# A hybrid Mamba-2 / attention layer: the token's norm factor moved behind the projections, x, B and C projected with activations stationary

## The chip, the cores and the metric

The kernel runs on one core of one Trainium2 chip. Every time is device microseconds (us) of that core for one execution of the whole layer; the metric is the median over runs.

## The reference, cut to what matters

```
h = rms_norm(x, mix_norm_w)                      # per token: x * rsqrt(mean(x*x)) * w
z, xbc, dt_raw, q, k, v, g_ssm, g_att = split(h @ w_in)
xbc = silu(causal_depthwise_conv(xbc, conv_w, conv_b))      # 4 taps along the tokens
xs, Bm, Cm = split(xbc)
dt = softplus(dt_raw + dt_bias)
y = ssd_chunked(xs, dt, A, Bm, Cm) + d_skip * xs            # 8 groups of 8 heads
y = group_norm(y * silu(z)) @ w_ssm_proj
o = diff_attention(q, k, v) @ w_attn_proj                   # 16 heads, q and k normed and rotated
x = x + (sigmoid(g_ssm) * y + sigmoid(g_att) * o) @ w_out
x = x + swiglu(rms_norm(x, ffn_norm_w))
```

There are 256 tokens of 2048 features, all in float32. `rms_norm` multiplies a token's row by one number, so `(x * r * w) @ W` is `r * ((x * w) @ W)`.

## The kernel before, in words

All weights, 385 MB, are streamed through a ring of four slots (`w_raw`, `w_hi`, `w_lo`) in **units** of 256 x 512 floats. For each unit SP issues one DMA (`load`, L301), ScalarE (ACT in the views) rounds it to `w_hi` (`split_hi`, L402), VectorE (DVE) subtracts to get `w_lo` (`split_lo`, L733), and TensorE (PE) multiplies three products hi*hi, hi*lo and lo*hi into PSUM. Eight units make a **chunk**: all 2048 input features against 512 columns. Sums alternate between two PSUM tiles, `acc[0]` and `acc[1]`; four more banks, `side`, serve everything else.

A unit is multiplied in one of two forms. `rows_unit` (L1280) holds 128 tokens of the activations stationary and moves 512 weight columns: 12 matmuls, tokens on partitions in the result. `cols_unit` (L1292) holds 128 weight columns stationary and moves the 256 tokens: 24 matmuls, channels on partitions, which is the layout that the convolution along the tokens wants. Before, `cols_unit` makes x (8 chunks), B and C (4 chunks); all else is `rows_unit`.

The order is written out by hand, one program for each engine. Each walks the same units `u` 0 to 7 of a chunk, and small work is hung on certain `u`. ScalarE and VectorE are four units ahead in the ring (`LEAD`), and `split_hi` waits until the slot's last reader is done. So **step u of ScalarE or VectorE begins when PE has finished its own unit u of the same chunk**, and whatever stands at a step stands behind that step's split. PE runs `between(u)` after its unit u.

The stages that the change touches:

- Start: x is loaded in two DMAs, squared on ScalarE (L422), the factor made on GpSimd (POOL), x scaled on VectorE (L753), transposed on PE (L1335), multiplied by the norm weight and split into `h_hi`, `h_lo`. All weight vectors are transposed in one go first (L1330). `keep_warm` (L1321) issues matmuls on ones.
- q and k, 8 chunks, then v, 4: `chunk_squares` (L443), `qk_chunk` (L807).
- B and C, then the attention gate, 4 chunks each, with two heads of attention hung on every chunk (`heads_between`, L1420).
- Attention output projection, 4 chunks (L1497): the convolution of B and C (L538, L975) and the steps that make dt (`dt_logits`, L946; `steps_of_dt`, L953) are hung on it.
- Eight groups, each an **x chunk** and a **z chunk** (L1571 to L1575). Behind the x chunk ScalarE and VectorE convolve the sums in `acc[0]` (L587, L1034). In the z chunk ScalarE makes silu of the result at step 1 (L613) and the decays at steps 2 and 3 (`exps`, L592), PE transposes the result after its unit 4 (L1560 to L1568, waits for `xs_ready`), and VectorE scales it at step 5 (L1065).

Softplus, the attention proper, the state-space products and everything from `w_ssm_proj` on are the same in both kernels.

Of the kernel before, what the change touches and what calls it, by code (L numbers as in the profile page):

```python
# [28 lines left out]
ALU = mybir.AluOpType  # L29
# [3 lines left out]
P = 128  # L33
# [25 lines left out]
WARM_START, WARM_TILE, WARM_UNIT = 24, 4, 8  # L59
# [25 lines left out]
R_BIAS, R_MIX = 0, XBC // P  # L85
R_FFN, R_SSM = R_MIX + KD, R_MIX + 2 * KD
# [51 lines left out]
def layer(nc, x, mix_norm_w, w_in, conv_w, conv_b, dt_bias, a_log, d_skip, ssm_norm_w, w_ssm_proj,  # L138
# [3 lines left out]
    with ctx:  # L142
# [44 lines left out]
        bc_raw = at("bc_raw", 135, [P, 2 * G, T])  # L187
# [31 lines left out]
        acs_b = at("acs_b", 179, [P, 2, HG // 2, T])  # L219
        conv_x = at("conv_x", 191, [P, CT, T])  # L220
# [34 lines left out]
        x_in = [sem(f"x_in{t}") for t in range(TT)]  # L255
        dve_step, pool_step = sem("dve_step"), sem("pool_step")
        ss_ready, rstd_ready = sem("ss_ready"), sem("rstd_ready")
        x_normed, side_T, side_hi, side_lo = sem("x_normed"), sem("side_T"), sem("side_hi"), sem("side_lo")
# [4 lines left out]
        sq_read = sem("sq_read")  # L263
        bc_first, bc_conv, bc_ready = sem("bc_first"), sem("bc_conv"), sem("bc_ready")
# [33 lines left out]
        def _(sp):  # L298
# [16 lines left out]
            for t in range(TT):  # L315
                sp.dma_start(x_row[:, t], x[0, t * P:(t + 1) * P, :]).then_inc(x_in[t], 16)
            for j in range(2):
                sp.dma_start(rows[0:R_CONV, j], conv_rows[j * R_CONV:(j + 1) * R_CONV, :]).then_inc(rows_in, 16)
            for first, last, vector in ((R_BIAS, R_MIX, conv_b), (R_MIX, R_FFN, mix_norm_w), (R_FFN, R_SSM, ffn_norm_w),
                                        (R_SSM, R_SUB, ssm_norm_w), (R_SUB, R_ALL, subln_w)):  # L320
                sp.dma_start(rows[first:last, 2], vector[0].rearrange("(m p) -> m p", p=P)).then_inc(rows_in, 16)  # L321
# [70 lines left out]
        def _(act):  # L392
            unit = Tally()
# [1298 lines left out]
```

## Time and profile before

| what | value |
|---|---|
| median of 3 runs | 2109.38 us (2109.18 to 2109.55) |
| the profiled execution | 2109.88 us, its span 2108.2 us |
| granted TensorE clock, mean | 0.999 |
| PE busy | 2100.5 us |
| VectorE / ScalarE / GpSimd busy | 1241.6 / 1011.8 / 136.1 us |
| read from HBM | 387.24 MB, 185 GB/s over the span |

The profile shows one execution. The span is from the first to the last instruction, and the profiled execution's own time is 1.7 us more. Busy time counts an instruction from its start to its end; matmuls overlap, so durations of single matmuls are not their cost. The cost of a stretch of matmuls is read from the chain of work that ended last, in which each piece is given with its start and length. An entry `[1.90 <-DMA rows]` at the end of a row says that the engine was idle for 1.90 us before it, and what ended the wait.

### The profile page before, as it was taken

To read this page: it belongs to the slowest core of one execution; us is meant where nothing else is said; L and a number is where in the kernel's file an instruction comes from. 1 tells how busy PE (TensorE), PEld (TensorE's weight loads), DVE (VectorE), ACT (ScalarE), POOL (GpSimd) and SP (SyncE) were. 2 spreads that over 40 slices of the span, in tenths; PEclk is the share of its full clock that TensorE was granted. 3 is DMA by queue.
4 is the path that set the end of the run, shared out by engine and by line. 5 is a ranking of instruction groups with operands and counts; after the bars stand their busy time and mean duration, and the time that the engine had idled before them with its cause. 6 is when DMAs were issued, how large, how long until landed. Compare 5 with 4: busy or idle time off the path is not lost.

```text
span 2108.2 us, 30108 instructions
## 1 busy us (share of the span) xinstructions
PE 2100.5 (100%) x10853; PEld 1787.6 (85%) x10853; DVE 1241.6 (59%) x1397; ACT 1011.8 (48%) x1286; POOL 136.1 (6%) x165
## 2 busy tenths in 40 slices
PE   9999999999999999999999999999999999999999
PEld 8888899878899999999888888888888888888887
DVE  6677456665867777777664555554544455444443
ACT  5444445554556555555654433454444444434332
POOL 1111000000012222222000000000000000000000
PEclk9999999999999999999999999999999999999999
DMA  6666665554565655555676655566666666656664
GB/s 217 209 189 196 194 198 160 169 153 148 192 206 177 185 182 185 179 179 179 180 231 194 193 188 190 183 189 190 189 189 189 189 189 188 190 190 201 201 197 140
DMA packets 206329, 394.60 MB, mean 187 GB/s; under 512 B 15601, under 2 KB 20386, under 8 KB 205746
## 3 DMA queue, kind: packets, MB, share of 16 engines
q1 hardware_dynamic: 203778, 385.00, 60.0%
q0 software_dynamic: 2336, 8.46, 1.3%
q8 instruction: 45, 0.74, 0.1%
q14 instruction: 26, 0.21, 0.0%
q10 hardware_dynamic: 144, 0.20, 0.0%
HBM read 387.24 MB, written 2.16 MB: 185 GB/s over the span
## 4 chain that ended last, share of the span: by engine, by line
PE 99%; DMA 0%; SPq 0%; DVE 0%; issue 0%; ACT 0%; DVEq 0%; ACTq 0%
PE acc L1288 80%; PE acc L1302 13%; PE side L1318 2%; PE side L1516 1%; PE side L1392 1%; PE side L1522 0%; PE side L1465 0%; DMA rows<-in_subln_w 0%; PE side L1387 0%; PE side L1407 0%; PE side L1408 0%; PE side L1409 0%; PE side L1556 0%; PE side L1557 0%; SPq L321 0%; PE acc L1324 0%
## 5 line engine op out<-in xcount | busy, mean ns | idle before, releaser
L738 DVE TENSOR_TENSOR w_lo<-w_raw,w_hi 128x1024 fp32r<-128x1024 f32 x712 | 908.9, 1282 | 779.7 <-ACT w_hi L409 776.5
L409 ACT ACTIVATE w_hi<-w_raw 128x1024 fp32r<-128x1024 f32 x712 | 751.8, 1059 | 1010.5 <-PE acc L1288 855.9
L1288 PE MATMUL acc<-w_hi,h_hi 128*128 128x512 f32 x896 | 354.6, 396 | 0.3 <-DVE w_lo L738 0.2
L1288 PE MATMUL acc<-w_hi,h_lo 128*128 128x512 f32 x896 | 349.4, 390 | 0.0
L1288 PE MATMUL acc<-w_lo,h_hi 128*128 128x512 f32 x896 | 349.1, 390 | 0.0
L1288 PE MATMUL acc<-w_hi,x2T_hi 128*128 128x512 f32 x704 | 275.1, 391 | 0.0
L1288 PE MATMUL acc<-w_hi,x2T_lo 128*128 128x512 f32 x704 | 274.2, 389 | 0.0
L1288 PE MATMUL acc<-w_lo,x2T_hi 128*128 128x512 f32 x704 | 274.0, 389 | 0.0
L1302 PE MATMUL acc<-h_hi,w_hi 128*128 128x256 f32 x768 | 223.4, 291 | 0.0
L1302 PE MATMUL acc<-h_hi,w_lo 128*128 128x256 f32 x768 | 217.4, 283 | 0.0
L1302 PE MATMUL acc<-h_lo,w_hi 128*128 128x256 f32 x768 | 217.3, 283 | 0.0
L1288 PEld LDWEIGHTS acc<-w_hi,h_lo 128*128 128x128 f32 x896 | 168.2, 188 | 35.5
L1288 PEld LDWEIGHTS acc<-w_hi,h_hi 128*128 128x128 f32 x896 | 168.4, 188 | 35.2 <-issue 2.2
L1288 PEld LDWEIGHTS acc<-w_lo,h_hi 128*128 128x128 f32 x896 | 168.5, 188 | 33.3 <-issue 0.2
L1288 PEld LDWEIGHTS acc<-w_hi,x2T_lo 128*128 128x128 f32 x704 | 132.2, 188 | 27.6
L1288 PEld LDWEIGHTS acc<-w_lo,x2T_hi 128*128 128x128 f32 x704 | 132.2, 188 | 27.1
L1288 PEld LDWEIGHTS acc<-w_hi,x2T_hi 128*128 128x128 f32 x704 | 132.2, 188 | 27.0
L1302 PEld LDWEIGHTS acc<-h_hi,w_hi 128*128 128x128 f32 x768 | 147.1, 192 | 3.6 <-issue 3.3
L1302 PEld LDWEIGHTS acc<-h_lo,w_hi 128*128 128x128 f32 x768 | 147.3, 192 | 2.0 <-issue 1.7
L1302 PEld LDWEIGHTS acc<-h_hi,w_lo 128*128 128x128 f32 x768 | 147.1, 192 | 0.0
L1288 PE MATMUL acc<-w_hi,a_hi 128*128 128x512 f32 x352 | 137.1, 389 | 0.0
L1288 PE MATMUL acc<-w_lo,a_hi 128*128 128x512 f32 x352 | 137.0, 389 | 0.0
(224 smaller groups left out, 2337.4 us busy)
## 6 DMA issues: line engine op xcount, KB each, us to landing
w_raw<-in_w_in SPq DMA_DIRECT2D x320, 512.0 KB, 4.4
w_raw<-in_w_ffn_gate SPq DMA_DIRECT2D x88, 512.0 KB, 3.6
w_raw<-in_w_ffn_up SPq DMA_DIRECT2D x88, 512.0 KB, 3.6
w_raw<-in_w_ffn_down SPq DMA_DIRECT2D x88, 512.0 KB, 3.9
w_raw<-in_w_ssm_proj SPq DMA_DIRECT2D x64, 512.0 KB, 3.6
w_raw<-in_w_attn_proj SPq DMA_DIRECT2D x32, 512.0 KB, 3.6
w_raw<-in_w_out SPq DMA_DIRECT2D x32, 512.0 KB, 3.6
acs_b<-acs_scratch POOLq DMA_DIRECT2D x16, 512.0 KB, 6.3
```

The source lines that it names most:

```text
L409: nc.scalar.activation(w_hi[:, r], w_raw[:, r], ACT.Copy).then_inc(hi_ready, 1)
L738: nc.vector.tensor_tensor(w_lo[:, r], w_raw[:, r], w_hi[:, r].bitcast(F32), ALU.subtract).then_inc(lo_ready, 1)
L1288: done = nc.tensor.matmul(acc[p][:, t], a[:, k0 + kk, cut], w[:, r, kk], start=first and kk == n == 0, stop=last and kk == UK - 1 and n == 2)
L1302: done = nc.tensor.matmul(out_at, w[:, r, kk, cut], a[:, k0 + kk], start=first and kk == n == 0 and c % 2 == 0, stop=last and kk == UK - 1 ...
L1318: return nc.tensor.transpose(out_at, in_, ident)
L1392: last = nc.tensor.matmul(side[:, 1 + m, first:first + width], qkT[half, 0, q * P:(q + 1) * P], qkT[half, 1, 0:width], start=False, stop=q ...
L1516: nc.tensor.matmul(side[:, t, cut], decay[:, h, t], xdt[:, t, cut], start=True, stop=True)
```

## The change

- x, B and C are made by `rows_unit` too; `cols_unit` is gone. Their sums lie with tokens on partitions and are transposed back on PE: B and C from `bc_row`, 8 transposes after unit 1 of each chunk of the attention projection (`bc_columns`), the first of them behind a wait for `dt_u`; x from `x_proj`, 8 transposes into `acc[0]` after unit 0 of the z chunk.
- The convolution starts from these transposes. For B and C it moves one step later, to steps 2 to 4. For x it moves from the end of the x chunk into the z chunk: first taps on ScalarE at step 1, the other taps on VectorE at steps 1 and 2, silu on ScalarE from step 1 to step 3, between the two halves of `exps`. `acc[0]` is freed at step 2 of the z chunk.
- `dt_logits` moves from step 2 to step 1 of its chunk.
- The token's factor is no longer multiplied into x. `h_hi` and `h_lo` come straight from x; the factor is applied where sums leave PSUM, as the scale of ScalarE's copies, each now two instructions of 512 columns for one of 1024, in `dt_logits`, and for q and k by one more multiplication on GpSimd.
- Start: x comes in four quarters between the first weights; the squares move to steps 2 and 3 of the first chunk; only `mix_norm_w` is transposed ahead, the other vectors after unit 6 of the first chunk (`vector_columns`), copied by ScalarE at step 7 (`cols_ready`, for which PE waits ahead of the second chunk, as before); their DMAs and those of the small tables are issued behind the fifth and sixth weight; fewer matmuls on ones.

The diff, cut to its core:

```diff
-WARM_START, WARM_TILE, WARM_UNIT = 24, 4, 8
+WARM_START, WARM_TILE, WARM_UNIT = 14, 4, 3
...
+            def quarter(q):
+                cut = slice(q * CW, (q + 1) * CW)
+                sp.dma_start(x_row[:, :, cut], x[0, :, cut].rearrange("(t p) d -> p t d", p=P)).then_inc(x_in[q], 16)
...
             for c in range(4):
                 for u in range(UPC):
+                    if c == 0 and u < 2:
+                        quarter(u)
                     load(w_in, u * UK, COL_Q + c * CW)
                     if c == 0 and u == RING - 1:
+                        quarter(2)
+                        quarter(3)
+                    if c == 0 and u == RING:
                         vectors = (dt_bias, a_log, d_skip, q_norm_w, k_norm_w, lambda_q1, lambda_k1, lambda_q2, lambda_k2)
...
+                    if c == 0 and u == RING + 1:
+                        for j in range(2):
+                            sp.dma_start(rows[0:R_CONV, j], conv_rows[j * R_CONV:(j + 1) * R_CONV, :]).then_inc(rows_in, 16)
+                        for first, last, vector in ((R_BIAS, R_FFN, conv_b), (R_FFN, R_SSM, ffn_norm_w),
+                                                    (R_SSM, R_SUB, ssm_norm_w), (R_SUB, R_ALL, subln_w)):
+                            sp.dma_start(rows[first:last, 2], vector[0].rearrange("(m p) -> m p", p=P)).then_inc(rows_in, 16)
...
+                    if head and u in (2, 3):
+                        t = u - 2
+                        for q in range(4):
+                            act.wait_ge(x_in[q], 16)
+                        nc.scalar.activation(qk[:, 0, 8 * t:8 * t + 8], x_row[:, t].rearrange("p (a b c) -> p a b c", a=8, b=2),
+                                             ACT.Square, accum_out=x_ss[:, t:t + 1]).then_inc(ss_ready, 1)
+                    if head and u == UPC - 1:
+                        act.wait_ge(rows_T, 1)
+                        nc.scalar.activation(taps[:].rearrange("p j m -> p (j m)"), acc[1][:, 0, 0:2 * R_CONV], ACT.Copy).then_inc(cols_ready, 1)
+                        nc.scalar.activation(cols[:, R_BIAS:R_ALL], acc[1][:, 0, 2 * R_CONV + R_BIAS:2 * R_CONV + R_ALL],
+                                             ACT.Copy).then_inc(cols_ready, 1)
...
+                for t in range(TT):
+                    last = nc.scalar.activation(sq[:, t], acc[c][:, t], ACT.Square, scale=x_rstd[:, t:t + 1])
+                last.then_inc(sq_read, 1)
...
                 for c in range(2):
                     chunk_with_heads(i * 4 + 2 * c)
-                    nc.scalar.activation(bc_raw[:, bass.ds(i * (2 * CT) + c * CT, CT)], sums(c), ACT.Copy).then_inc(acc_free[c], 1)
+                    for t in range(TT):
...
-                    if u == 0:
+                    if u == 2:
+                        act.wait_ge(bc_T, c + 1)
                         for n in range(CT):
...
-                for n in range(CT):
-                    last = conv_first_taps(sums(0)[:, n], g * CT, conv_x[:, n], n)
-                    if n % 2:
-                        last.then_inc(conv_first, 1)
+                for t in range(TT):
+                    last = nc.scalar.activation(x_proj[:, t], acc[0][:, t], ACT.Copy, scale=x_rstd[:, t:t + 1])
+                last.then_inc(x_rows_ready, 1)
...
-                        act.wait_ge(conv_done, g + 1)
-                        nc.scalar.activation(conv_x[:], conv_x[:], ACT.Silu).then_inc(xs_ready, 1)
+                        act.wait_ge(x_T, g + 1)
+                        for n in range(CT):
+                            last = conv_first_taps(sums(0)[:, n], g * CT, conv_x[:, n], n)
+                        last.then_inc(conv_first, 1)
                     if u == 2:
                         exps(g, 0, head)
                     if u == 3:
+                        act.wait_ge(conv_done, g + 1)
+                        nc.scalar.activation(conv_x[:], conv_x[:], ACT.Silu).then_inc(xs_ready, 1)
                         exps(g, 1, head)
                     if u == 5:
...
             nc.vector.memset(ones[:], 1.0).then_inc(ones_ready, 1)
-            for t in range(TT):
...
             def dt_logits():
-                by_tile = "p (t h) -> p t h"
                 dve.wait_ge(dt_sum, 1)
-                link(nc.vector.tensor_tensor(v.rearrange(by_tile, h=HS), side[:, 2, 0:TT * HS].rearrange(by_tile, h=HS),
-                                             dt_bias_b[:].unsqueeze(1).broadcast_to([P, TT, HS]), ALU.add))
+                for t in range(TT):
+                    last = nc.vector.scalar_tensor_tensor(out=v[:, t * HS:(t + 1) * HS], in0=side[:, 2, t * HS:(t + 1) * HS],
+                                                          scalar=x_rstd[:, t:t + 1], in1=dt_bias_b[:], op0=ALU.mult, op1=ALU.add)
+                link(last)
                 nc.vector.scalar_tensor_tensor(out=mag, in0=v, scalar=-1.0, in1=v, op0=ALU.mult, op1=ALU.min).then_inc(dt_u, 1)
...
                     split_lo()
-                    if 1 <= u < TAPS:
-                        if u == 1:
+                    if c == 0 and u == 1:
+                        dt_logits()
+                    if 2 <= u <= TAPS:
+                        back = u - 1
+                        if back == 1:
                             dve.wait_ge(bc_first, c + 1)
                         for n in range(CT):
-                            last = conv_other_taps(bc_raw[:, c * CT + n], c * CT + DI // P, bc[:, c * CT + n], n, u)
-                        if u < TAPS - 1:
+                            last = conv_other_taps(side_columns()[:, n], c * CT + DI // P, bc[:, c * CT + n], n, back)
+                        if back < TAPS - 1:
                             link(last)
                         else:
                             last.then_inc(bc_conv, 1)
-                    if c == 0 and u == 2:
-                        dt_logits()
...
                             tail_gated(g - 1)
                         if u == 6:
                             tail_normed(g - 1)
...
-                            last = conv_other_taps(sums(0)[:, n], g * CT, conv_x[:, n], n, back)
-                        if back < TAPS - 1:
-                            link(last)
...
-                dve.wait_ge(conv_done, g + 1)
-                nc.vector.sem_inc(acc_free[0], 1)
+            def conv_taps(g, back):
+                for n in range(CT):
+                    last = conv_other_taps(sums(0)[:, n], g * CT, conv_x[:, n], n, back)
+                if back < TAPS - 1:
+                    link(last)
+                else:
+                    last.then_inc(conv_done, 1)
...
                         tail_transposed(g - 1)
+                    if u == 1:
+                        dve.wait_ge(conv_first, g + 1)
+                        conv_taps(g, 1)
+                        conv_taps(g, 2)
+                    if u == 2:
+                        conv_taps(g, 3)
+                        dve.wait_ge(conv_done, g + 1)
+                        nc.vector.sem_inc(acc_free[0], 1)
                     if u == 3:
...
...
+            pe.wait_ge(mix_in, 16)
+            nc.tensor.transpose(acc[1][:, 1, 0:KD], rows[R_MIX:R_BIAS, 2], ident[0:KD, 0:KD]).then_inc(mix_T, 1)
...
+            def vector_columns():
+                pe.wait_ge(rows_in, 6 * 16)
+                nc.tensor.transpose(acc[1][:, 0, 0:R_CONV], rows[0:R_CONV, 0], ident[0:R_CONV, 0:R_CONV])
...
-            pe.wait_ge(x_normed, TT + 1)
+                pe.wait_ge(x_in[q], 16)
+                for b in (2 * q, 2 * q + 1):
+                    h_columns(b, 0)
+                    h_columns(b, 1).then_inc(side_T, 1)
...
                 if u + 4 < KD // 2:
+                    pe.wait_ge(x_in[(u + 4) // 2], 16)
                     h_columns(u + 4, 0)
                     h_columns(u + 4, 1).then_inc(side_T, 1)
+                if u == UPC - 2:
+                    vector_columns()
...
-                        chunk((cols_unit, rows_unit)[n], c, h_hi, h_lo, between=heads_between(i * 4 + (8 * n + 2 * c)))
+                        chunk(c, h_hi, h_lo, between=heads_between(i * 4 + (8 * n + 2 * c)))
...
+            def bc_columns(c):
+                if c == 0:
+                    pe.wait_ge(dt_u, 1)
+                    pe.wait_ge(o_sums, NA + STARTED)
+                else:
+                    pe.wait_ge(bc_conv, c)
+                to_columns(bc_row, c * CW).then_inc(bc_T, 1)
...
+            def branch_between(c):
+                def between(u):
+                    if c == 0 and u == 0:
+                        dt_rows()
+                    if u == 1:
+                        bc_columns(c)
+                    if c == 0 and u == UPC - 2:
...
+                        pe.wait_ge(x_rows_ready, g + 1)
+                        for n in range(CT):
+                            for t in range(TT):
+                                at_col = (n % 2) * T + t * P
+                                last = transpose(acc[0][:, n // 2, at_col:at_col + P], x_proj[:, t, n * P:(n + 1) * P])
+                        last.then_inc(x_T, 1)
```

How the instructions stand on ScalarE in the first z chunk, steps 0 to 3 (`conv_x` is the convolved x, `decay` the decays), before:

```order
L409 ACTIVATE w_hi<-w_raw 128x1024 [waits mm_done,raw_in1]
L610 ACTIVATE cb<-side 128x384 [waits cb_sum]
L613 ACT_TABLE_LOAD
L613 ACTIVATE conv_x<-conv_x 128x1024 [waits conv_done]
L409 ACTIVATE w_hi<-w_raw 128x1024 [waits mm_done,raw_in2]
L601 ACT_TABLE_LOAD
L601 ACTIVATE decay<-acs_b,neg_acs 128x128 [waits acs_masked]
L601 ACTIVATE decay<-acs_b,neg_acs 128x128 x7
```

and on ScalarE in the same place of the changed kernel, from step 1 on:

```order
L421 ACTIVATE w_hi<-w_raw 128x1024 [waits mm_done,raw_in1]
L642 ACTIVATE cb<-side 128x384 [waits cb_sum]
L500 ACTIVATE conv_x<-acc,cols,taps 128x256 [waits x_T]
L500 ACTIVATE conv_x<-acc,cols,taps 128x256 x3
L421 ACTIVATE w_hi<-w_raw 128x1024 [waits mm_done,raw_in2]
L633 ACTIVATE decay<-acs_b,neg_acs 128x128 [waits acs_masked]
L633 ACTIVATE decay<-acs_b,neg_acs 128x128 x7
L421 ACTIVATE w_hi<-w_raw 128x1024 [waits mm_done,raw_in3]
L652 ACT_TABLE_LOAD
L652 ACTIVATE conv_x<-conv_x 128x1024 [waits conv_done]
L633 ACT_TABLE_LOAD
```

The first taps came in from the x chunk, silu went from step 1 to step 3, behind the first half of the decays, and it has a table load on each side. In the other seven groups the first half of the decays has a table load ahead of it too, in both kernels.

VectorE in the same z chunk of the changed kernel, from the chunk's splits on (before, the twelve taps stood ahead of step 0):

```order
L888 SCALAR_TENSOR_TENSOR conv_x<-acc,taps,conv_x 128x255 [waits conv_first]
L888 SCALAR_TENSOR_TENSOR conv_x<-acc,taps,conv_x 128x255 x3
L888 SCALAR_TENSOR_TENSOR conv_x<-acc,taps,conv_x 128x254 [waits dve_step]
L888 SCALAR_TENSOR_TENSOR conv_x<-acc,taps,conv_x 128x254 x3
L778 TENSOR_TENSOR w_lo<-w_raw,w_hi 128x1024 [waits hi_ready,dve_step]
L888 SCALAR_TENSOR_TENSOR conv_x<-acc,taps,conv_x 128x253 x4
L778 TENSOR_TENSOR w_lo<-w_raw,w_hi 128x1024 [waits conv_done,hi_ready]
```

Eight taps stand behind the split of step 1 (in all groups but this first one with the transposed y, `yT`, between them), and the last four behind the split of step 2.

VectorE at the head of the attention projection of the changed kernel (`soft` holds dt's logits; L990 sets `dt_u`):

```order
L778 TENSOR_TENSOR w_lo<-w_raw,w_hi 128x1024 [waits hi_ready] x2
L987 SCALAR_TENSOR_TENSOR soft<-side,small,dt_bias_b 128x64 [waits dt_sum]
L987 SCALAR_TENSOR_TENSOR soft<-side,small,dt_bias_b 128x64
L990 SCALAR_TENSOR_TENSOR soft<-soft 128x128 [waits dve_step]
L778 TENSOR_TENSOR w_lo<-w_raw,w_hi 128x1024 [waits hi_ready]
L888 SCALAR_TENSOR_TENSOR bc<-side,taps,bc 128x255 [waits bc_first]
```

The logits stand behind the split of step 1, ahead of all taps; before, they stood behind the taps of step 2, and nothing on PE waited for them in that chunk.

## Rows read from the trace of the kernel before

**Rows 1.** The page: busy time by engine; shares of the chain that ended last

```profile
PE 2100.5 (100%) x10853; PEld 1787.6 (85%) x10853; DVE 1241.6 (59%) x1397; ACT 1011.8 (48%) x1286; POOL 136.1 (6%) x165
PE 99%; DMA 0%; SPq 0%; DVE 0%; issue 0%; ACT 0%; DVEq 0%; ACTq 0%
```

**Rows 2.** Chain of work, one x and z chunk: start us, length us, engine, tile, line

```profile
772.59 11.51 PE acc L1302 x96
...
787.50 0.87 PE side L1318 x8
788.37 10.91 PE acc L1288 x48
799.28 0.87 PE side L1318 x8
```

**Rows 3.** Chain of work, first units of chunks of B, C (L1302), attention gate (L1288)

```profile
280.79 2.88 PE acc L1302 x24
...
309.88 2.86 PE acc L1302 x24
...
397.31 2.85 PE acc L1288 x12
...
425.87 2.77 PE acc L1288 x12
```

**Rows 4.** Order of time, ACT, z chunk: start us, us, engine, line, operation, [idle before]

```profile
785.11 1.91 ACT L471 ACTIVATE conv_x<-acc,cols,taps 128x256 f32<-128x256 f32 x4
...
791.16 1.06 ACT L409 ACTIVATE w_hi<-w_raw 128x1024 fp32r<-128x1024 f32 x1 [3.19 <-PE acc L1288]
792.12 0.47 ACT L610 ACTIVATE cb<-side 128x384 f32<-128x384 f32 x1
793.68 1.06 ACT L613 ACTIVATE conv_x<-conv_x 128x1024 f32<-128x1024 f32 x1 [1.09 <-DVE conv_x L850]
...
795.71 1.28 ACT L601 ACT_TABLE_LOAD   x1
797.00 2.45 ACT L601 ACTIVATE decay<-acs_b,neg_acs 128x128 f32<-128x128 f32 x8
```

**Rows 5.** Order of time, DVE, the same z chunk

```profile
788.95 4.69 DVE L850 SCALAR_TENSOR_TENSOR conv_x<-acc,taps,conv_x 128x254 f32<-128x254 f32 x10 [0.15 <-DVE conv_x L850]
...
796.14 1.22 DVE L1022 TENSOR_TENSOR yT<-side,cols 128x1024 f32 x1
797.27 1.22 DVE L738 TENSOR_TENSOR w_lo<-w_raw,w_hi 128x1024 fp32r<-128x1024 f32 x1
```

**Rows 6.** Order of time, DVE, the two instructions of the logits

```profile
530.11 0.29 DVE L949 TENSOR_TENSOR soft<-side,dt_bias_b 128x128 f32<-128x128 f32 x1
530.43 0.29 DVE L951 SCALAR_TENSOR_TENSOR soft<-soft 128x128 f32<-128x128 f32 x1
```

**Rows 7.** Order of time, the start, all engines

```profile
6.39 1.91 ACT L422 ACTIVATE qk<-x_row 128x2048 f32<-128x2048 f32 x1 [3.04 <-DMA x_row<-in_x]
...
10.61 0.27 PE L1330 MATMUL acc<-cst,rows 96*128 96x96 f32 x1 [1.90 <-DMA rows<-in_subln_w]
...
11.11 0.33 ACT L426 ACTIVATE taps<-acc 128x192 f32<-128x192 f32 x1
...
11.33 0.26 ACT L427 ACTIVATE cols<-acc 128x113 f32<-128x113 f32 x1
...
14.30 0.84 ACT L434 ACTIVATE h_hi<-side,cols 128x256 fp32r<-128x256 f32 x2 [2.71 <-PE side L1318]
...
15.25 0.88 DVE L758 SCALAR_TENSOR_TENSOR h_lo<-side,cols,h_hi 128x256 fp32r<-128x256 f32 x2 [1.48 <-ACT h_hi L434]
...
17.48 0.47 PE L1288 MATMUL acc<-w_hi,h_hi 128*128 128x512 f32 x1 [0.19 <-DVE w_lo L738]
```

**Rows 8.** Stretches of the start: busy by engine, PEclk (granted clock), DMA share, GB/s

```profile
12.00:14.00 2.00, 2.00 (x12) 2.00 (x12) 1.42 (x2) 0.00 (x0) 0.32 (x1) 0.50 1.05 389
14.00:16.00 2.00, 2.00 (x13) 2.00 (x13) 0.75 (x2) 1.70 (x4) 0.00 (x0) 0.64 0.65 170
```

More of the change, by code:

```diff
@@ L622, in z_chunk @@
                 chunk_done()
-                nc.scalar.activation(z_row[:], acc[1][:], ACT.Silu).then_inc(z_ready, 1)
+                for t in range(TT):
+                    last = nc.scalar.activation(z_row[:, t], acc[1][:, t], ACT.Silu, scale=x_rstd[:, t:t + 1])
+                last.then_inc(z_ready, 1)
                 act.wait_ge(z_ready, g + 1)
@@ L1290, in rows_unit, with chunk @@
                 done.then_inc(mm_done, 1)
-            def cols_unit(p, k0, mov_hi, mov_lo, first, last):
-                r = unit.n % RING
-                pe.wait_ge(lo_ready, unit.step())
-                for kk in range(UK):
-                    for c in range(CT):
-                        out_at = acc[p][:, c // 2, (c % 2) * T:(c % 2 + 1) * T]
-                        cut = slice(c * P, (c + 1) * P)
-                        for n, (w, a) in enumerate(((w_hi, mov_hi), (w_hi, mov_lo), (w_lo, mov_hi))):
-                            done = nc.tensor.matmul(out_at, w[:, r, kk, cut], a[:, k0 + kk], start=first and kk == n == 0 and c % 2 == 0,
-                                                    stop=last and kk == UK - 1 and n == 2, skip_group_check=True)
-                done.then_inc(mm_done, 1)
-            def chunk(kind, p, hi, lo, units=UPC, between=None):
+            def chunk(p, hi, lo, units=UPC, between=None):
                 pe.wait_ge(acc_free[p], pair.now(1))
                 for u in range(units):
-                    kind(p, u * UK, hi, lo, u == 0, u == units - 1)
+                    rows_unit(p, u * UK, hi, lo, u == 0, u == units - 1)
                     if between is not None:
@@ L1323, in keep_warm @@
                 for _ in range(times):
-                    nc.tensor.matmul(acc[1][:, 1, 0:P], ones[:], ones[:], start=True, stop=True)
+                    nc.tensor.matmul(acc[1][:, 0, 0:P], ones[:], ones[:], start=True, stop=True)
             pe.wait_ge(ones_ready, 1)
@@ L1522, in y_products @@
                     nc.tensor.matmul(side[:, 2], cb[:, P:2 * P], xdt_end[:], start=True, stop=True).then_inc(y_sum, 1)
-            def to_columns(tile, first):
-                for n in range(CT):
-                    for t in range(TT):
-                        at_col = (n % 2) * T + t * P
-                        last = transpose(side[:, 2 + n // 2, at_col:at_col + P], tile[:, t, first + n * P:first + (n + 1) * P])
-                return last
             def tail_between(g):
@@ L1581, in _ @@
             for c, between in enumerate((tail_between(G - 1), last_columns, None, None)):
-                chunk(rows_unit, c % 2, h_hi, h_lo, between=between)
+                chunk(c % 2, h_hi, h_lo, between=between)
             def merged_columns(c):
@@ L1625, in _ @@
             for c in range(D // CW):
-                chunk(rows_unit, c % 2, m_hi, m_lo, between=out_between(c))
+                chunk(c % 2, m_hi, m_lo, between=out_between(c))
             def first_ffn(u):
```

153 lines of the change are left out of this document (76 added, 77 removed).

## The prediction

> **What bounds the kernel now.** I read the page first. PE is busy for 2100.5 of 2108.2 us and 99% of the chain that ended last is its own work [rows 1]; VectorE and ScalarE are busy for about half of the span. So every matmul that is added or saved counts in full, and so does every wait that the change puts in front of PE, while work of the other engines is free as long as PE does not ask for it. The chain gives the price of PE's work, because single matmuls overlap in it. The timeline of ScalarE and VectorE inside one z chunk then shows how long the other engines need for what PE will wait for, and the timeline and the stretches of the start show what the first products wait for and how the clock takes a gap.
>
> The profiled execution took 2109.9 us, 0.5 more than the median. I sum against 2109.9 and take off 0.5 at the end.
>
> **x by the other form.** In the x chunk four units of the old form take 11.51 us, 2.878 each; in the z chunk four units of the form that replaces it take 10.91, 2.728 each [rows 2]. That is 0.150 saved per unit, over 64 units 9.6 us. Eight transposes take 0.87 us [rows 2]; one such block is added per group, 7.0 us. Net: **-2.6**. The Trainium skill ("TensorE: Matmul & The Clock Gate", Back-to-back issue gap) gives a full-speed matmul N/2.4 + 2.5 ns. By it a unit would save only 12 x 2.5 = 30 ns, 64 units 1.9 us, and the x stage would lose 5.1 instead of gaining 2.6, with the end 7.7 us later. The rows here differ from it, with five times that saving, and they decide.
>
> **B and C by the other form.** Chunks of B and C follow each other in 29.09 us (309.88 - 280.79), chunks of the gate, which have the same two heads hung on them and already use the form with tokens stationary, in 28.56 (425.87 - 397.31) [rows 3]. Four chunks save 4 x 0.53, **-2.1**. The four blocks of eight transposes in the attention projection cost 4 x 0.87, **+3.5**.
>
> **The wait in the z chunk.** This is the term that decides. PE transposes the convolved x after unit 4 and needs silu done by then; this place is not moved. Before, PE's transposes of rows 2 at 799.28 found silu done at 794.74 (793.68 + 1.06) [rows 2, 4], 4.5 us early, as the taps started behind the x chunk. Now the first taps wait for the transposes after unit 0, and stand behind ScalarE's split of step 1, which starts when PE ends unit 1: the row at 791.16 shows the engine idle for 3.19 us until then [rows 4]. From the end of unit 1 PE has three units, 3 x 2.73 = 8.2 us [rows 2], until it asks.
>
> VectorE's way there: ScalarE's split 1.06, VectorE's split 1.22, the transposed y 1.22, eight taps at 0.469 (4.69 for ten) 3.75, the split of step 2 1.22, four taps 1.88 [rows 4, 5], then silu 1.06 on ScalarE: 11.4 us. ScalarE's own way, in its order: split 1.06, `cb` 0.47, first taps 1.91, split 1.06, table load 1.28, half of the decays 2.45, split 1.06, table load for silu 1.28, silu 1.06 [rows 4]: 11.6 us. Neighbours overlap by some 0.1 us each, as 791.16 + 1.06 against 792.12 shows, and a few signals of under 0.1 us come on top. Both ways end at about 11.4, so shortening one alone would not help. PE waits 11.4 - 8.2 = 3.2 us in each of eight groups: **+25.6**. The bounds are 2.5 us (all overlaps, no signals) and 3.8 (no overlap, and taps slowed by PE's writes to the neighbouring sums), 20 to 30 for the eight. In the first group the transposed y and the first table load are missing, but the taps still cannot start before the first taps end, so I count it in full. Nothing later in the group gives it back: PE has no idle time into which the wait could move.
>
> **The wait for dt.** After unit 1 of the first chunk of the attention projection PE now waits for `dt_u`. ScalarE's split 1.06 and VectorE's split 1.22 [rows 4, 5] begin only at the end of that unit; then the logits, 0.29 for the pair that has become two halves, and 0.29 for the row that sets `dt_u` [rows 6]; with signals and the second half's fixed part 3.1 us, **+3.1**, once (2.6 to 3.6). Before, no wait on PE hung on this row. The chunks behind it ask for the taps of the chunk before, done at step 4, four units earlier: nothing.
>
> **The start.** The first product began at 17.48, behind x in full, squares, factor, scaling and transposes [rows 7]. Half of x had landed at 6.39, with the constants beside it. A quarter of x, the first weight and the constants are about as many bytes, so PE can begin to transpose at about 6.4. With the norm weights' transpose and copy (0.27 and 0.26), four transposes, half of 0.87 [rows 2], h_hi 0.84, the split 1.06 and 1.22 [rows 4, 5, 7], the first product comes at about 10.3, 7.2 earlier. Some of it goes back. The third quarter of x is the seventh of the pieces of 0.52 MB in SP's queue; at 389 GB/s [rows 8] the 2.6 MB behind the first 1.25 land at about 13.1, and PE asks at 13.0: 0.5 with signals. The three transposes of the other vectors now stand between products, 0.4 (0.27 for one, and they overlap). Ahead of the second chunk PE waits for `cols_ready`, which ScalarE sets behind its split of step 7: 1.06 + 0.33 + 0.26 [rows 4, 7] and signals, 1.9; before, this was long done. VectorE and GpSimd have a later factor for q and k, and a dent of 0.3 is possible in the second chunk. Together **-4.0**; I keep -7 (nothing goes back) and -1 (a slow clock during the first transposes) as ends. The other DMAs that were put behind the fifth and sixth weight hold up the sixth weight in SP's queue, but PE takes that one only five units after the first, over 13 us later.
>
> **The evictions** in two halves instead of one cost ScalarE the fixed part of a second instruction; the sums are freed seven units ahead of their next use. At nothing, under the cover of PE's next chunk.
>
> **The clock.** The trace has one gap on PE with work before and after it, 1.90 us ahead of 10.61 [rows 7]. A little later the granted clock is 0.50 for 2 us and 0.64 for the next two [rows 8], which cost 1.0 + 0.72 = 1.7 us of PE's time. The change makes ten gaps: eight of 3.2, one of 3.1 and one of 1.9. They are as long as that one or longer, but lie in denser work, so a fall behind each is not certain. Ends: none, 0, and all ten, 17. I take seven, nearer to the end that the one row shows: **+11.9**.
>
> **The sum.** 2109.9 - 2.6 - 2.1 + 3.5 + 25.6 + 3.1 - 4.0 = 2133.4; with the clock 2145.3; less 0.5, **2145**.
>
> **Rivals.**
> 1. *The clock holds at full speed through the gaps.* For it: the mean granted clock of the span is 0.999 and the work around each gap is dense. Against it: the gap of 1.9 us. Time: 2133. It decides on whether 3.2 us are long enough, which the trace cannot show.
> 2. *The z chunk does not wait, and the kernel is not slower.* The mechanism would be that ScalarE and VectorE reach step 1 earlier than the end of PE's unit 1, by 3.2 us or more, or that both ways are shorter than 8.2 us. Then there are no eight gaps and no clock falls behind them: 2133.4 - 25.6 - 0.5 = 2107, or 2104 if the logits come in time too. Against it: each split waits for its slot, as the 3.19 us of idle time before 791.16 show, and two ways of 11.4 us would both have to be a quarter shorter.
> 3. *The convolution drags VectorE.* If the taps, now inside the z chunk, delayed the splits of the units that follow, PE would wait for weights as well, some 3 us more per group: 2170. Against it: in the z chunk VectorE has eight splits of 1.22, twelve taps of 0.469 and the transposed y, 16.6 us, and a few more instructions of 1.2 us, in the 25 us that PE takes, and it is four units ahead.
> 4. *The change does not do what it says* in one point: the start gains nothing, because the constants or the first weight land late, or because the shorter run of matmuls on ones leaves the clock low. 4 to 6 us more than the forecast, inside the range.
>
> **The numbers.** The forecast has 0.60, the held clock 0.27, the z chunk without a wait 0.07, the drag 0.06. The range runs from the held clock with the lower bounds of the waits, 2133 less 4, to all ten falls with a poor start, 2145 + 5 + 5: 2129 to 2155. A measurement of this kernel tells 0.2%, 4.2 us, from no change. Slower has 0.92; same 0.05 and faster 0.03, both from rival 2 and a start better than I think.
>
> **What would show it.** In the changed profile: idle time of PE before the transposes of `conv_x` of about 3.2 us, eight times, ended by ScalarE's silu; one of about 3 us before the first transposes of `bc_row`, ended by VectorE; one of about 2 us ahead of the second chunk; the first product at about 10.3; groups that follow each other in some 2.9 us more than before (3.2 - 8 x 0.150 + 0.87) or, where the clock fell, 4.6; a granted clock below 1.00 behind most of the gaps. The forecast is wrong if PE shows no idle time in the z chunk, and its size is wrong if the clock stays at 1.00.

## The result, and the profile after

The changed kernel takes **2155.47 us** (median of 4 runs, 2151.81 to 2156.96) against 2109.47 for the kernel before beside it: ratio 1.0214, 95% interval 1.0202 to 1.0227. It is slower by 46 us. The forecast was 2145; the measured time lies 0.5 us above the upper end of the range. The profiled execution took 2156.96 us, its span 2155.3.

The page of the changed kernel, busy time and the chain by engine, as in [rows 1]:

```profile
PE 2115.4 (98%) x9768; PEld 1744.6 (81%) x9768; DVE 1227.4 (57%) x1395; ACT 1048.7 (49%) x1349; POOL 145.2 (7%) x173
...
PE 93%; ACT 3%; issue 1%; DVE 1%; DMA 1%; ACTq 0%; SPq 0%; POOL 0%; POOLq 0%; DVEq 0%
```

ScalarE now holds 3% of the chain. What PE waited for over the whole span (us in total, times, longest):

```profile
PE side L1355 <- ACT conv_x L652: 25.1, 8, 3.2
PE acc L1339 <- ACT cols L469: 3.6, 1, 3.6
PE side L1355 <- DVE soft L990: 3.2, 1, 3.2
PE acc L1367 <- DMA cst<-in_consts: 1.3, 1, 1.3
```

These are eight waits for silu of the convolved x, one for the columns ahead of the second chunk, one for the dt logits, and one for the constants. The waits for silu and the logits are 28.3 us of the 46. The rest shows in the chain of one z chunk and the group behind it (start, length), where [rows 2] had 0.87 us for the transposes and no wait:

```profile
707.48 1.06 ACT conv_x L652
708.58 1.97 PE side L1355 x8
710.55 18.31 PE acc L1339 x72
728.86 1.73 PE side L1578 x16
...
766.37 1.97 PE side L1355 x8
768.34 16.82 PE acc L1339 x72
785.16 1.73 PE side L1578 x16
```

The transposes take 1.97 instead of 0.87, and the 72 matmuls behind them 18.31. In the kernel before, the last group has the same 72:

```profile
1006.88 16.34 PE acc L1288 x72
```

Stretches around the first of the two gaps show why; the granted clock, as a share of full speed, is third from the right:

```profile
700.00:706.00 6.00, 5.37 (x24) 4.13 (x22) 5.73 (x12) 5.97 (x13) 0.00 (x0) 1.00 0.32 89
706.00:708.00 2.00, 0.00 (x0) 0.00 (x0) 1.78 (x4) 1.97 (x3) 0.00 (x0) 0.95 0.56 126
708.00:710.00 2.00, 1.42 (x7) 1.42 (x8) 1.60 (x2) 1.97 (x3) 0.00 (x0) 0.50 0.53 159
710.00:712.00 2.00, 2.00 (x7) 1.68 (x6) 0.00 (x0) 2.00 (x8) 0.00 (x0) 0.50 0.71 240
...
714.00:716.00 2.00, 2.00 (x8) 1.55 (x8) 1.63 (x2) 0.73 (x1) 0.00 (x0) 0.85 0.17 20
```

After three idle microseconds the clock stands at 1.2 GHz (0.50) instead of 2.4 (1.00) from 708 to beyond 714. Behind the second gap it is 0.50 for 766 to 768 and back at 1.00 from 770 on.

Both chains can be cut at the same work, which says where the 47.0 us by which the last product comes later in the profiled execution arise (the last column is the sum of the forecast's terms other than the clock):

| place | before, us | after, us | difference | forecast without clock |
|---|---|---|---|---|
| to the end of B's first unit | 283.66 | 283.32 | -0.3 | -4.0 |
| from there to the dt products | 227.96 | 225.13 | -2.8 | -2.1 |
| dt products to the first x product | 95.08 | 103.89 | +8.8 | +6.6 |
| first x product to the last group's x transposes done | 400.18 | 439.52 | +39.3 | +23.0 |
| from there to the last product | 1097.15 | 1099.16 | +2.0 | 0 |

### The profile page after: what moved, and what is told of

Its sections match the earlier page's. It is cut to its first block, busy times and chain, and to the rows that moved or that the text cites. A ratio compares the mean times of both kernels' runs of the same rounds, so it can differ in the third digit from the quotient of the medians.

```text
span 2155.3 us, 28037 instructions
## 1 busy us (share of the span) xinstructions
PE 2115.4 (98%) x9768; PEld 1744.6 (81%) x9768; DVE 1227.4 (57%) x1395; ACT 1048.7 (49%) x1349; POOL 145.2 (7%) x173
## 4 chain that ended last, share of the span: by engine, by line
PE 93%; ACT 3%; issue 1%; DVE 1%; DMA 1%; ACTq 0%; SPq 0%; POOL 0%; POOLq 0%; DVEq 0%
PE acc L1339 86%; PE side L1355 3%; PE side L1578 1%; ACT decay L633 1%; PE side L1434 1%; ACT conv_x L500 1%; ACT w_hi L421 0%; ACT L633 0%; ACT conv_x L652 0%; DVE w_lo L778 0%; PE side L1584 0%; PE acc L1355 0%; ACT L652 0%; DMA cst<-in_consts 0%; PE side L1507 0%
## 5 line engine op out<-in xcount | busy, mean ns | idle before, releaser
L1339 PE MATMUL acc<-w_hi,h_hi 128*128 128x512 f32 x1280 | 516.9, 404 | 4.8 <-ACT cols L469 3.6
L1339 PE MATMUL acc<-w_hi,h_lo 128*128 128x512 f32 x1280 | 504.4, 394 | 0.0
L1339 PE MATMUL acc<-w_lo,h_hi 128*128 128x512 f32 x1280 | 503.9, 394 | 0.0
L1339 PEld LDWEIGHTS acc<-w_hi,h_hi 128*128 128x128 f32 x1280 | 244.2, 191 | 59.3 <-issue 6.2
L1339 PEld LDWEIGHTS acc<-w_hi,h_lo 128*128 128x128 f32 x1280 | 243.2, 190 | 52.5
L1339 PEld LDWEIGHTS acc<-w_lo,h_hi 128*128 128x128 f32 x1280 | 243.8, 190 | 49.8 <-issue 1.9
L1339 PE MATMUL acc<-w_hi,a_lo 128*128 128x512 f32 x352 | 137.1, 389 | 0.0
L1339 PE MATMUL acc<-w_hi,y_hi 128*128 128x512 f32 x256 | 100.0, 391 | 0.0
L1339 PE MATMUL acc<-w_hi,y_lo 128*128 128x512 f32 x256 | 99.8, 390 | 0.0
L1339 PE MATMUL acc<-w_lo,y_hi 128*128 128x512 f32 x256 | 99.7, 390 | 0.0
```

What stands on the lines that cost most here:

```text
L1339: done = nc.tensor.matmul(acc[p][:, t], a[:, k0 + kk, cut], w[:, r, kk], start=first and kk == n == 0, stop=last and kk == UK - 1 and n == 2)
```

## The experiments

Every time is a median of four runs or more on a chip that also ran the kernel before (2109.5 to 2110.1).

**Matmuls on ones in the gaps** (`e1_warm`), to separate the wait from the clock that falls behind it:

```diff
                     if u == 4:
+                        for _ in range(26):
+                            nc.tensor.matmul(side[:, 1, 0:P], ones[:], ones[:], start=True, stop=True)
                         pe.wait_ge(xs_ready, g + 1)
```

> The changed kernel, with 26 matmuls of 128x128 on ones put on TensorE ahead of the wait for silu in each z chunk (at the 0.11 us of a row of the start some 2.9 us of work in a gap of 3.1). Theory: the groups are longer than before by the waits (8 x 3.1 = 25 us) and by the clock that falls behind each of them (about 17 us). Then the transposes come no earlier, but the granted clock stays at 1.00 behind them: groups of about 54.5 us instead of 56.3 to 57.8, in all 2138 us. Rival: what the groups lose beyond the waits is late weights or a slower VectorE; then nothing changes, 2155, and the matmuls on ones may even add some us.

Measured 2161.45 (2160.57 to 2161.97), neither of the two. The view counts each such matmul as two rows, so one costs 0.223 us and not 0.11; the 26 took 5.80 us and lengthened each gap by 2.7, some 21 us in all. Behind them the clock stayed at 1.00. So 6 us more in all with 21 us more of work speaks for the clock; with half the matmuls it can be read directly.

**Half as many** (`e5_warm13`), the same edit with 13:

> The changed kernel with 13 matmuls of 128x128 on ones in the gap of each z chunk instead of 26: in the run with 26 they took 5.80 us a group, 0.223 each, and so lengthened a gap of 3.1 by 2.7. Theory (the clock's fall behind the gaps costs about 17 us): 13 take 2.9 us, the transposes come where they came, the granted clock stays at 1.00, groups of 54.4 to 54.7 us, in all 2137 to 2141. Rival (something else than the clock makes the groups longer than the wait): groups of 56 us or more, 2150 to 2155.

Measured 2140.97 (2140.05 to 2141.72). The chain of the same two groups (start, length):

```profile
706.25 1.09 PE side L1355 x8
707.35 16.37 PE acc L1339 x72
723.71 1.73 PE side L1578 x16
...
762.29 16.35 PE acc L1339 x72
778.64 1.73 PE side L1578 x16
```

The stretches around the first of these gaps, with the granted clock third from the right:

```profile
704.00:708.00 4.00, 3.68 (x30) 3.36 (x29) 3.04 (x4) 3.96 (x5) 0.00 (x0) 1.00 0.61 155
708.00:712.00 4.00, 4.00 (x20) 3.27 (x19) 1.05 (x1) 3.86 (x9) 0.00 (x0) 1.00 0.30 108
```

PE still cannot transpose before silu is done; a group takes 54.93 us (778.64 - 723.71), with a clock of 1.00. Nothing else was changed, so the difference between 2155.47 and 2140.97, 14.5 us, is about what the clock's falls cost. The medians also hold what differs between executions ahead of the groups, the fall behind the dt gap for one. In the two profiled executions, from the first x product to the last product of all, it is 16.0 us (612.34 to 2151.01 in the changed kernel, 611.44 to 2134.11 here).

**ScalarE's way alone shortened** (`e2_silu2`): silu ahead of `exps(g, 0)` at step 2.

```diff
                     if u == 2:
+                        act.wait_ge(conv_done, g + 1)
+                        nc.scalar.activation(conv_x[:], conv_x[:], ACT.Silu).then_inc(xs_ready, 1)
                         exps(g, 0, head)
                     if u == 3:
-                        act.wait_ge(conv_done, g + 1)
-                        nc.scalar.activation(conv_x[:], conv_x[:], ACT.Silu).then_inc(xs_ready, 1)
                         exps(g, 1, head)
```

> The changed kernel, with silu of the convolved x on ScalarE ahead of the first half of the decays instead of behind it. That takes 2.45 us of decays, a split of 1.06 and up to two table loads of 1.28 out of ScalarE's way to silu and leaves VectorE's way as it is. Theory: both ways end within half a microsecond of each other, so VectorE's way takes over: TensorE's wait is 2.7 to 2.8 us instead of 3.1, the last wait is ended by silu right behind the taps, the clock falls as before, in all 2149 to 2155 us. Rival: ScalarE's order alone makes the wait; then it is nearly gone and the time is about 2113.

Measured 2161.56 (2160.72 to 2164.86). The wait went as expected, the total, above 2155, did not. What PE waited for in the x and z chunks:

```profile
PE side L1355 <- ACT conv_x L650: 22.1, 8, 2.8
PE side L1355 <- DVE y_row L1056: 6.9, 6, 1.3
PE acc L1339 <- DVE w_lo L778: 3.2, 3, 1.1
```

22.1 us instead of 25.1: with ScalarE's way out of the question, VectorE's taps (707.23 + 1.64 = 708.87) let silu start at 708.90, and little was gained. The two rows, in order of time:

```profile
707.23 1.64 DVE L888 SCALAR_TENSOR_TENSOR conv_x<-acc,taps,conv_x 128x253 f32<-128x253 f32 x4
```

```profile
708.90 1.06 ACT L650 ACTIVATE conv_x<-conv_x 128x1024 f32<-128x1024 f32 x1 [5.60 <-DVE conv_x L888]
```

So both ways ended close together. Two new waits, of 10.1 us together, stand on work that now comes late: the normed y of the group before, and `w_lo`.

**VectorE's way shortened too** (`e7_both`): the edit above, and the transposed y behind the taps.

```diff
-                    if u == 1 and not head:
-                        tail_transposed(g - 1)
                     if u == 1:
                         dve.wait_ge(conv_first, g + 1)
...
+                    if u == 2 and not head:
+                        tail_transposed(g - 1)
```

> The changed kernel with both ways to silu shortened: silu ahead of the decays on ScalarE, and on VectorE the transposed y (1.22 us) behind the taps instead of ahead of them. With silu alone moved the wait went from 3.1 to 2.76 us, and silu then started 0.05 us behind the last tap. Theory (the later of two ways decides, and VectorE's is now alone): the wait falls by the 1.22 to 1.5 to 1.6 us. The late decays still cost the waits that the silu run had (10 us for y's transposes and late weights), so 2145 to 2152 in all. Rival: VectorE's way does not depend on what stands ahead of the taps, as they wait for ScalarE's first taps anyway; then the wait stays at 2.7.

Measured 2160.72 (2160.09 to 2161.24), not the theory's 2145 to 2152. The rival was right on the taps. VectorE in one z chunk of this kernel:

```profile
698.08 1.23 DVE L778 TENSOR_TENSOR w_lo<-w_raw,w_hi 128x1024 fp32r<-128x1024 f32 x1 [3.65 <-ACT w_hi L421]
700.41 3.45 DVE L888 SCALAR_TENSOR_TENSOR conv_x<-acc,taps,conv_x 128x255 f32<-128x255 f32 x8 [1.11 <-ACT conv_x L500]
...
707.16 1.22 DVE L1062 TENSOR_TENSOR yT<-side,cols 128x1024 f32 x1 [0.40 <-DVE conv_x L888]
```

The taps start 2.33 us after the split of step 1, as they did in the run before (702.51 - 700.18). Where the transposed y had stood there is now 1.11 us of idle time, ended by ScalarE's first taps. The transposed y had been free, and behind the taps it became the last thing that PE's transposes wait for (us in total, times, longest):

```profile
PE side L1355 <- DVE yT L1062: 23.9, 7, 3.4
```

So the two ways share their first part, ScalarE's `cb` and first taps, 2.3 us (0.47 + 1.92 less overlap); VectorE's split and transposed y lie beside it.

**The transposes of x later** (`e3_late`): in the z chunk, PE's after unit 6 instead of 4, and the steps behind them on ScalarE and VectorE at 7 instead of 5 (three numbers).

> The changed kernel, with the transposes of the convolved x after unit 6 of the z chunk instead of unit 4, and the steps behind them on VectorE and ScalarE at 7 instead of 5. Theory: silu ends some 11.4 us after unit 1 and TensorE now asks at 13.6, so the eight waits are gone, and with them the clock's falls (25 + 17 us): groups of 51.3 to 51.7 us, in all 2111 to 2114 us. Rival: the steps behind the transposes are now late for the next x chunk, and a wait of about the same length stands there, ahead of the products of y or in a late weight: 2130 or more.

Measured 2118.55 (2116.64 to 2119.76), ratio 1.0041 (1.0027 to 1.0055): 37 us of the 46 are gone. No wait for silu is left; PE waits 0.7 us in all in these chunks, for late weights, and the clock is 1.00. The groups:

```profile
666.15 1.73 PE side L1578 x16
...
718.10 1.73 PE side L1578 x16
```

The same rows before:

```profile
661.93 1.73 PE side L1516 x16
...
713.61 1.73 PE side L1516 x16
```

A group takes 51.95 us (718.10 - 666.15), 0.27 more than the 51.68 before, and not the expected 51.3 to 51.7. So the form itself gained nothing yet. Eight times that surplus is 2 to 5 us, about what the total lies above the expected 2111 to 2114.

**The two single waits** (`e4_waits`): B's and C's transposes after unit 2, their convolution one step later; in the start, the small tables ahead of the fifth weight (`u == RING - 1`), the vectors' rows behind the eighth (`u == RING + 3`), the columns copied at step 6 (`UPC - 2`).

> The changed kernel, with the two single waits taken on: B's and C's transposes after unit 2 instead of 1 (the steps of their convolution one later), and in the start the small tables issued ahead of the fifth weight, where the queue stands idle from 5.9 to 11.5 us, the rows of the vectors behind the eighth weight, and the vectors' columns copied at step 6 instead of 7. Theory: the wait of 3.2 us behind the dt logits shrinks to about 0.5 and its clock fall goes (4 us in all); the sixth weight comes some 5 us earlier, ScalarE is no longer late, and the wait of 3.6 us ahead of the second chunk shrinks below 1 (3 to 4 us): 2147 to 2149. Rival: the start's loss hangs on VectorE's and GpSimd's work for q and not on these waits; then only the 4 us of dt come, 2151.

Measured 2150.82 (2148.54 to 2152.28). The dt part came as expected: a wait of 0.5 instead of 3.2. The start gained nothing: the wait of 3.6 us for the columns is gone, but others of 2.3 (`h_lo`) and 0.9 us (x) came. The time is the rival's 2151; that VectorE's and GpSimd's work for q decides is not shown by it. ScalarE there, in order of time:

```profile
23.93 1.06 ACT L421 ACTIVATE w_hi<-w_raw 128x1024 fp32r<-128x1024 f32 x1 [8.71 <-DMA w_raw<-in_w_in]
```

And PE, which transposes x for the next unit:

```profile
27.09 0.94 PE L1355 MATMUL side<-cst,x_row 128*128 128x128 f32 x4 [2.31 <-DVE h_lo L793]
```

The tables now held up the fifth weight, and the split of h behind it. The long stretch of PE's own work began at 51.95 us; in the changed kernel at 51.81.

**The squares earlier** (`e6_squares`):

```diff
-                    if head and u in (2, 3):
-                        t = u - 2
+                    for t in range(TT if head and u == 0 else 0):
                         for q in range(4):
...
-                    if head and u == UPC - 1:
+                    if head and u == UPC - 2:
                         act.wait_ge(rows_T, 1)
```

> The changed kernel, with the two squares of x on ScalarE at step 0 of the first chunk, where it then waits 5.9 us for the sixth weight, instead of steps 2 and 3, and the columns of the vectors copied at step 6 instead of 7. Theory: what ate the start is the order of ScalarE's work, two squares of 1.9 us each between late splits, with the columns, VectorE's set-up and the whole work for q behind them. All of it comes 3.8 us earlier: no wait of 3.6 us ahead of the second chunk, the gap at 51.8 gone or below 0.5, B and C begin at 276 instead of 280.5, in all 2151. Rival: the sixth weight itself, landed at 24.9, sets the end; then B and C begin at 280 or later and the time stays at 2155.

Measured 2148.94 (2144.56 to 2152.11). To see why, first ScalarE in the start of the changed kernel, in order of time:

```profile
24.97 1.06 ACT L421 ACTIVATE w_hi<-w_raw 128x1024 fp32r<-128x1024 f32 x1 [5.91 <-DMA w_raw<-in_w_in]
...
28.51 1.92 ACT L464 ACTIVATE qk<-x_row 128x2048 f32<-128x2048 f32 x1
...
32.07 1.93 ACT L464 ACTIVATE qk<-x_row 128x2048 f32<-128x2048 f32 x1
...
37.14 2.93 ACT L421 ACTIVATE w_hi<-w_raw 128x1024 fp32r<-128x1024 f32 x3
```

PE there, with the first products of the first and of the second chunk:

```profile
11.58 0.47 PE L1339 MATMUL acc<-w_hi,h_hi 128*128 128x512 f32 x1 [0.42 <-DVE w_lo L778]
...
40.48 0.50 PE L1339 MATMUL acc<-w_hi,h_hi 128*128 128x512 f32 x1 [3.56 <-ACT cols L469]
```

The sixth weight lets ScalarE stand idle for 5.91 us, then the two squares come one after the other between splits, and the columns wait behind three splits. In the run with the squares earlier they lie in that idle time (ScalarE, in order of time):

```profile
19.28 1.91 ACT L462 ACTIVATE qk<-x_row 128x2048 f32<-128x2048 f32 x1
...
21.17 1.91 ACT L462 ACTIVATE qk<-x_row 128x2048 f32<-128x2048 f32 x1
...
25.11 1.06 ACT L421 ACTIVATE w_hi<-w_raw 128x1024 fp32r<-128x1024 f32 x1 [1.94 <-DMA w_raw<-in_w_in]
```

The wait for the columns is gone, and B's first unit ends at 279.97 instead of 283.32, although 1.5 us were lost to late quarters of x in this execution. Six executions that run the changed kernel's instructions up to this place (its own and those of `e1_warm`, `e2_silu2`, `e3_late`, `e5_warm13` and `e7_both`) end that unit at 283.3 to 285.6, so 3.4 us is more than their scatter. The sixth weight came no earlier: ScalarE's order was the cause. Not all of the shorter time is due to it: in the profiled execution 5.8 us of 9.3 arise behind the first x product, where three z gaps passed without a fall of the clock.

**All repairs** (`e8_all`): `e3_late` and `e6_squares`, and of `e4_waits` the part on B and C.

> The changed kernel with all repairs: x's last transposes after unit 6, B's and C's transposes after unit 2, squares at step 0 and columns at step 6 of the first chunk. Theory: the run with x's transposes late stood at 2118.5; less 3.6 to 4.6 for the dt wait and 4.3 for the start it gives 2110 to 2111, no more than the kernel before: the form with tokens stationary saves some 0.15 us a unit, and the transposes back take it again. Rival: moved together, the repairs get in each other's way, as they share ScalarE and VectorE; then 2114 or more.

Measured 2109.03 (2108.72 to 2110.20), ratio 0.9996 (0.9987 to 1.0006): no difference from the kernel before.

**Four small moves more** (`e9_more`), on top of that:

```diff
                         nc.scalar.activation(conv_x[:], conv_x[:], ACT.Silu).then_inc(xs_ready, 1)
+                    if u == 4:
                         exps(g, 1, head)
...
-                    if u == 4:
+                    if u == 5:
                         decays(g, 1)
...
-                    if u == 2:
+                    if u == (3 if c == 0 else 2):
                         bc_columns(c)
...
-                    if c == 0 and u == 5:
+                    if c == 0 and u == 7:
                         steps_of_dt()
```

(ScalarE's and VectorE's steps for the first chunk of B move with it, and the constants' DMA is issued ahead of the norm weights'.)

> The run with all repairs, with four small moves more: the second half of the decays one step later (4 on ScalarE, 5 on VectorE), so that the split of step 4, whose weight came 0.1 to 0.2 us late in that run, no longer stands behind it; the first of B's and C's transposes after unit 3 instead of 2; the steps of dt at 7 instead of 5 of the first chunk; the constants issued ahead of the norm weights. Theory: the waits left on TensorE go, some 0.3 us in each of seven groups, 0.9 us around dt and 0.4 in the start, 3 us in all, so 2105 to 2107, just about measurably faster than before. Rival: what is left in the groups is not waiting but the slower first matmul behind each change of work; then 2108 to 2109, the same as before.

Measured **2104.16** (2103.80 to 2104.50), ratio 0.9974 (0.9964 to 0.9984): 0.26% faster than the kernel before, and 0.8 us below the range of its theory. In its chain (start, length):

```profile
708.04 1.73 PE side L1577 x16
...
729.54 0.98 PE side L1354 x8
730.52 0.87 PE acc L1354 x8
731.40 16.37 PE acc L1338 x72
...
759.53 1.73 PE side L1577 x16
```

A group takes 51.49 us without any wait, 0.19 less than the 51.68 before. Cut at the same work as in the table, its profiled execution stands against the one before at -5.6 us to the end of B's first unit (278.08), -2.5 from there to the dt products (503.55), +3.5 from there to the first x product (602.13) and -1.6 from there to the last product (2097.86). So the new form with all its transposes back is worth 0.6 us of these 6.2, and the start the other 5.6.

## Why the prediction came out as it did

- **The z chunk's wait.** Forecast 3.2 us in eight groups, 25.6; measured 25.1. The place, the releaser and the length held; the first group's was only 2.5, as ScalarE's first table load is missing there and VectorE's way alone decides. One step of the working was wrong though its sum was right: VectorE's way was summed with the transposed y in it, and that lies beside ScalarE's first taps (`e7_both`). The shared first part is as long as what was put there, so the sum stood.
- **The dt wait.** Forecast 3.1; measured 3.2, and it went with one unit more (`e4_waits`).
- **The clock was mis-sized.** Forecast seven falls of ten at 1.7 us, 11.9. In the profiled execution it fell behind all eight z gaps and the dt gap, though not behind the 3.6 us in the start. The transposes beyond 1.09 us and the 72 matmuls beyond 16.35 sum to 16.1 us over the eight groups, as `e5_warm13` bears out with 16.0: three groups lose 2.8 to 2.9, the five others 1.35 to 1.62. Behind the dt gap the transposes lose 0.87 and the 96 matmuls 0.76 (22.55 against 21.79 in `e5_warm13`), 1.6. Together 17.7: nine falls and not seven, at a mean of 2.0 and not 1.7. The first rival, that the clock holds, is refuted.
- **The start was mis-sized, and here a step failed.** Forecast -4.0, measured -0.3, outside the ends of -7 and -1. The first product came at 11.58 instead of 10.3, mostly as the constants landed at 7.4 and not at 6.4 (the terms given there add up to 10.5 before any overlap). That the DMAs behind the fifth and sixth weight "hold up the sixth weight in SP's queue, but PE takes that one only five units after the first" overlooked that ScalarE takes it first, in order, and that the squares, the columns and VectorE's work for q stand behind it. `e6_squares` shows it: 3.4 us come back by ScalarE's order alone.
- **The form.** Forecast -2.6 for the x stage from 0.150 a unit. In `e9_more`, where nothing waits, eight units and 0.98 us more of transposes make a group 0.19 shorter, so a unit saves (0.19 + 0.98) / 8 = 0.146. In the changed kernel nothing of it is left: over the stage 39.3 + 2.0 - 25.1 - 16.1 = +0.1. The working had left out that transposes take 1.09 us at full clock behind a gap and not 0.88 (eight, 1.7), and y's, now followed by x's, 0.98 and not 0.87 (seven, 0.8). By the gap that the Trainium skill ("TensorE: Matmul & The Clock Gate", Back-to-back issue gap) gives for a matmul by itself a unit would save 0.030, an estimate, and the group would be 0.74 longer. The rows decide, and they bear the larger figure out.
- **The other rivals.** The z chunk does wait. VectorE did not drag: the weights come in time in the changed kernel, as no wait for `w_lo` stands in the x and z chunks there. The start gained next to nothing, as the fourth rival had it: 1.0 us was lost to late constants, as it said, and most of the rest to ScalarE's order, which it had not named.

Against the forecast of 2145.3 for a profiled execution, the one of the changed kernel took 2157.0. The start is +3.7 of these 11.7 us, the clock +5.8 (17.7 - 11.9), the form +2.7, the dt stage beside wait and clock +0.5, B and C -0.7, the z waits -0.5: all the larger misses have the same sign.

## What to carry to other kernels

A product form that is cheaper by 5% a unit is worth nothing until its result arrives in the layout that the next step wants without a wait: here 1.2 us a group stood against 0.98 us of transposes and a 3.1 us wait. With the waits gone it was still worth only 0.6 us in all, and the start, changed along with it, 5.6; only the cut by stages tells the two apart. When a step is moved into a chunk, count from the step's beginning to the place where the bottleneck engine asks for it, and move the asking place too. Where a gap on TensorE can't be avoided, independent matmuls of its length are worth trying in it: 13 of them gave back 14.5 us, though the wait stayed; 26 were too long and cost 6.

## What was not expected of the hardware

**The same gap sometimes lets the clock fall and sometimes not.** The dt wait was 3.18 us in each of seven executions. Six of them run the same instructions up to it, as their edits lie behind it. In the changed kernel and in `e1_warm` the transposes behind it took 1.96 and 1.93 us. In `e2_silu2`, `e3_late`, `e5_warm13` and `e7_both` they took 1.09, the 96 matmuls behind them 21.8, and the clock stayed at 1.00. In the seventh, `e6_squares`, it fell only behind the transposes. The chain (start, length) in the changed kernel:

```profile
523.41 1.96 PE side L1355 x8
525.37 22.55 PE acc L1339 x96
```

and in `e6_squares`, where the granted clock is 0.50 from 522 to 524:

```profile
519.99 1.09 PE side L1353 x8
521.08 23.39 PE acc L1337 x96
```

In `e6_squares` three z gaps passed without a fall (1.09 and 16.35 to 16.37 us), then each of the others had one. In the changed kernel the falls repeat with every third group: the 72 matmuls take 17.97, 18.31 and 16.82 us, again and again. So the length of a gap does not decide alone; the repeats suggest that where it lies in time does too, but no run tried that by itself. The Trainium skill ("TensorE: Matmul & The Clock Gate", Part 1: The HAM clock gate) says that what the clock gate looks at runs free of the kernel, so that one kernel changes its clock at different places from run to run. The rows agree: of six executions of the same instructions two had a fall behind the same gap and four had none. The scatter of the times does not follow from the falls alone: `e7_both`, which has them, stays within 2160.09 to 2161.24, and the changed kernel spreads over 2151.81 to 2156.96. Exactly when a gap is taken stays open.
